# Feed-forward of a two-layer decoder step: the sample tile's projections share one PSUM bank

### What is the reference?

```python
def conv_ffn(h, w_up, conv_w, conv_b, w_down, prev):
    """up-projection -> causal depthwise conv (width 3) -> SiLU(a) * b -> down-projection."""
    L = h.shape[1]
    up = h @ w_up                                            
    ext = jnp.concatenate([prev.astype(up.dtype), up], axis=1)
    c = conv_b + conv_w[0] * ext[:, 0:L]
    for j in range(1, CONV_W):
        c = c + conv_w[j] * ext[:, j:j + L]
    a, b = jnp.split(c, 2, axis=-1)
    y = (jax.nn.silu(a) * b).astype(h.dtype)
    return y @ w_down, ext[:, L:]                            

# in each of the 2 layers, after the mixer and the cross-attention:
        h = rms_norm(x, p['norm_ffn'][l])
        ff, conv_state = conv_ffn(h, p['ffn_w_up'][l], p['ffn_conv_w'][l], p['ffn_conv_b'][l],
                                  p['ffn_w_down'][l], s_conv[l])
        x = x + ff
```

### What was edited?

For the sample tile, the up-projection's chunks are written side by side into one bank (2 x 4 chunks x 64 columns = 512), and so are the down-projection's eight output slices. TensorE takes a bank once for each of the two; the bank is free again after ScalarE's read of the last chunk, or VectorE's add. ScalarE's reads of the chunks wait for the last chunk's matmuls. The eight adds of 128x64 become one of 128x512 after the last output slice. The prompt tiles' code is the same.

```diff
--- before.py
+++ after.py
@@ -452,12 +452,21 @@
         g, ti = ffn_steps[si - 2] if si >= 2 else (0, 0)
         return ti if l == 1 and g == NG - 1 else None
 
+    def up_bank(l, si, j, half):
+
+        n, smp = tl512[ffn_steps[si][1]][1:]
+        col = (2 * j + half) * NS
+        return bank("ups", l, si)[:, col:col + NS] if smp else bank("up", l, si, j, half)[:, :n]
+
     def pe_ffn_up(l, si):
         g, ti = ffn_steps[si]
         s0, n, smp = tl512[ti]
         r = g % 2
+        gs = groups[g][1]
+        if smp:
+            take(("ups", l, si), turn(0, 8), cc0_ok.at(l, si, gs - 1, 1))
         for j, half, c, q in ffn_chunks(si):
-            ps = take(("up", l, si, j, half), turn(0, 8), cc0_ok.at(l, si, j, half))
+            ps = up_bank(l, si, j, half) if smp else take(("up", l, si, j, half), turn(0, 8), cc0_ok.at(l, si, j, half))
             pe.wait_ge(ld_wup[r].at(l, g, 1))
             pe.wait_ge(h_ok.at("f", l, ti))
             for k in range(KD):
@@ -473,8 +482,10 @@
         s0, n, smp = tl512[ti]
         r = g % 2
         gs = groups[g][1]
+        if smp:
+            take(("dns", l, si), turn(0, 8), xf_ok.at(l, si, KD - 1))
         for oc in range(KD):
-            ps = take(("dn", l, si, oc), turn(0, 8), xf_ok.at(l, si, oc))
+            ps = bank("dns", l, si)[:, NS * oc:NS * oc + NS] if smp else take(("dn", l, si, oc), turn(0, 8), xf_ok.at(l, si, oc))
             pe.wait_ge(ld_wdn[r].at(l, g))
             for j in range(gs):
                 pe.wait_ge(y_ok.at(l, si, j))
@@ -516,7 +527,7 @@
         s0, n, smp = tl512[ti]
         nseq, L = (NSEQ_S, LS) if smp else (1, n)
         for j, half, c, q in ffn_chunks(si):
-            ps = bank("up", l, si, j, half)
+            ps = up_bank(l, si, j, half)
             ev = f_ext[q % 4][:, :nseq * (L + 2)].rearrange("p (s l) -> p s l", s=nseq)
             pv = ps[:, :n].rearrange("p (s l) -> p s l", s=nseq)
             cv = f_cc[q % 4][:, :n].rearrange("p (s l) -> p s l", s=nseq)
@@ -524,7 +535,7 @@
                 o = ffn_order[q - 4]
                 act.wait_ge(tap0_ok.at(l, *o[:3]))
                 act.wait_ge(post_ok.at(l, *o[:3]))
-            act.wait_ge(up_ok.at(l, si, j, half))
+            act.wait_ge(up_ok.at(l, si, groups[g][1] - 1, 1) if smp else up_ok.at(l, si, j, half))
             act(A.copy(ev[:, :, 2:L + 2], pv)).then_inc(*ext_ok.done(l, si, j, half))
             if q >= 4:
                 act.wait_ge((silu_ok if half == 0 else y_ok).at(l, o[0], o[1]))
@@ -572,6 +583,13 @@
     def dve_ffn_down(l, si):
         g, ti = ffn_steps[si]
         s0, n, smp = tl512[ti]
+        if smp:
+            if g > 0:
+                dve.wait_ge(xf_ok.at(l, si - NTF, KD - 1))
+            dve.wait_ge(dn_ok.at(l, si, KD - 1))
+            xs = x[:, :, s0:s0 + NS]
+            dve(V.tensor_tensor(xs, xs, bank("dns", l, si).rearrange("p (k t) -> p k t", k=KD), ALU.add)).then_inc(*xf_ok.done(l, si, KD - 1))
+            return
         for oc in range(KD):
             if g > 0:
                 dve.wait_ge(xf_ok.at(l, si - NTF, oc))
```

### What did one profiled run look like?

How to read it: one execution, slowest core, us unless ns; L and a number is a source line. 1 busy time by engine, 2 the same in 40 slices (tenths; PEclk the granted TensorE clock), 3 DMA queues, 4 the chain that set the end, 5 groups by cost and what they waited for, 6 DMA issues and landing times.

```text
span 2615.7 us, 39023 instructions; the slowest of 8 cores (2590.7 to 2615.7 us)
## 1 busy us (share of the span) xinstructions
PE 2139.8 (82%) x14600; PEld 1155.3 (44%) x14772; DVE 1820.9 (70%) x3342; ACT 1364.5 (52%) x2572; POOL 529.7 (20%) x1205
## 2 busy tenths in 40 slices
PE   3788754478698899999978888886888899999984
PEld 2566522234344344444435656663344344444441
DVE  3666699874245989888985556543325798889896
ACT  3677561254234755555545565543333665555555
POOL 1244300000110222122211322311110222222211
PEclk9888975689799999999998989988979999999997
DMA  9111100426973330231235121134995303311103
GB/s 198 54 49 45 37 5 1 61 40 106 158 102 59 49 49 6 44 49 25 33 52 99 49 57 57 51 63 70 146 135 88 60 1 49 49 18 32 25 1 145
DMA packets 157374, 158.21 MB, mean 60 GB/s; under 512 B 9328, under 2 KB 128512, under 8 KB 157184
## 3 DMA queue, kind: packets, MB, share of 16 engines
q0 software_dynamic: 97296, 101.25, 27.2%
q1 hardware_dynamic: 59888, 54.45, 7.0%
HBM read 228.90 MB, written 28.02 MB: 98 GB/s over the span
## 4 chain that ended last, share of the span: by engine, by line
PE 47%; DVE 28%; ACT 10%; issue 7%; DMA 5%; POOL 2%; SPq 0%; DVEq 0%; POOLq 0%; ACTq 0%
PE bank L464 12%; PE bank L1232 8%; PE bank L481 7%; DVE s_cc L559 5%; PE bank L993 4%; DVE s_x L579 4%; PE bank L1634 3%; PE bank L841 3%; DVE s_cc L561 3%; DMA s_x_kt<-kTc 3%; PE bank L1277 3%; PE bank L326 2%; ACT s_x_sq L308 1%; DVE s_x_h L334 1%; DVE s_c_S L1372 1%
## 5 line engine op out<-in xcount | busy, mean ns | idle before, releaser
L464 PE MATMUL bank<-s_f_h,s_wup 128*128 128x512 bf16 (+1 forms) x3442 | 656.4, 347 | 52.0 <-DVE s_x L579 46.1
L464 PEld LDWEIGHTS bank<-s_f_h,s_wup 128*128 128x128 bf16 x3520 | 302.5, 99 | 399.5 <-DVE s_x L579 52.0
L528 ACT COPY s_ext<-bank 128x512 f32<-128x512 f32 (+1 forms) x440 | 222.5, 506 | 303.4 <-PE bank L464 303.2
L481 PE MATMUL bank<-s_yb,s_wdn 128*128 128x512 bf16 (+1 forms) x1748 | 335.3, 348 | 29.6 <-ACT s_cc L531 24.5
L559 DVE SCALAR_TENSOR_TENSOR s_cc<-s_ext,s_cw,s_cc 128x512 f32<-128x512 f32 (+1 forms) x440 | 287.5, 653 | 73.0 <-ACT s_cc L531 67.0
L531 ACT ACTIVATE s_cc<-bank,s_cb,s_cw 128x512 f32<-128x512 f32 (+1 forms) x440 | 312.4, 712 | 0.0
L561 DVE SCALAR_TENSOR_TENSOR s_cc<-s_ext,s_cw,s_cc 128x512 f32<-128x512 f32 (+1 forms) x440 | 289.7, 658 | 15.6
L437 POOL COPY s_tail<-s_ext 128x2 f32<-128x2 f32 x352 | 120.4, 342 | 710.4 <-ACT s_ext L528 709.8
L579 DVE TENSOR_TENSOR s_x<-s_x,bank 128x512 f32<-128x512 f32 (+1 forms) x480 | 247.1, 590 | 0.0
L481 PEld LDWEIGHTS bank<-s_yb,s_wdn 128*128 128x128 bf16 x1760 | 150.7, 99 | 207.3 <-ACT s_cc L531 33.8
L539 ACT ACTIVATE s_sa<-s_cc 128x512 f32<-128x512 f32 (+1 forms) x220 | 122.2, 555 | 124.3 <-DVE s_cc L561 124.0
(11 more groups left out here) (413 smaller groups left out, 3357.0 us busy)
## 6 DMA issues: line engine op xcount, KB each, us to landing
s_wup<-ffn_up POOLq DMA_DIRECT2D x20, 1024.0 KB, 13.4
s_x_kt<-kTc POOLq DMA_DIRECT2D x32, 512.0 KB, 20.1
s_x_vt<-vc POOLq DMA_DIRECT2D x32, 512.0 KB, 18.6
s_wdn<-ffn_dn POOLq DMA_DIRECT2D x10, 1024.0 KB, 21.4
s_x<-xT SPq DMA_DIRECT2D x8, 1024.0 KB, 25.8
s_wkv<-wkv POOLq DMA_DIRECT2D x8, 1024.0 KB, 22.2
s_c_sl<-st_gla SPq DMA_DIRECT2D x32, 256.0 KB, 3.0
gla_s<-s_c_sl SPq DMA_DIRECT2D x32, 256.0 KB, 2.2
```

The source lines that it names most:

```text
L464: i = pe(T.matmul(ps[:, :n], f_wup[r][:, k, half, 128 * j:128 * j + 128], f_h[ti][:, k, :], start=(k == 0), stop=(k == KD - 1)))
L481: i = pe(T.matmul(ps[:, :n], f_wdn[r][:, j, 128 * oc:128 * oc + 128], f_yb[si % 2][:, j, :n], start=(j == 0), stop=(j == gs - 1)))
L528: act(A.copy(ev[:, :, 2:L + 2], pv)).then_inc(*ext_ok.done(l, si, j, half))
```

### How long did it take before?

| | |
|---|---|
| time, three runs | 2608.1, 2612.62 (median), 2741.75 us |
| profiled execution, its own span (slowest core, 4) | 2615.7 us |
| spans of the 8 cores | 2590.7 to 2615.7 us |
| TensorE matmuls (PE) busy | 2139.8 us, 82% |
| VectorE (DVE) busy | 1820.9 us, 70% |
| ScalarE (ACT) busy | 1364.5 us, 52% |
| GpSimd (POOL) busy | 529.7 us, 20% |
| chain of waits: PE, DVE, ACT | 47%, 28%, 10% of the span |
| up-projection matmuls, L464 | 656.4 us busy, 52.0 us idle before, 46.1 of it until DVE L579 |
| down-projection matmuls, L481 | 335.3 us busy, 29.6 us idle before, 24.5 of it until ACT L531 |

### What happened to the run time?

Change in run time: -2.3%.

The changed kernel takes 2550.55 us (median of four runs, 2549.13 to 2552.68) against 2611.49 us: a ratio of 0.9768 with a 95% interval of 0.9755 to 0.9781, 2.3% faster. The profiled executions span 2550.9 us after and 2615.7 us before, 64.8 us apart.

The account below looks back on a forecast made before the run. TensorE was taken to bound the feed-forward (20.7 us per 512-column step, VectorE 19.6), except in the last group. Eight places of 6 us (48 us), last groups and tail made 50 to 54 us; 50 kept: 2562 us, range 2547 to 2592.

Parts of the forecast that it names:

- TensorE's waits of 0.67 and 3.04 us: Behind the sample's down-projection: 0.67 us for ScalarE's bank reads and 3.04 us for VectorE's late add all go.
- The slow matmuls behind the wait: Up-projection behind the 3.04 us wait: it takes 16.18 us against 13.98 otherwise; the slow start goes, about 2 us.
- VectorE has slack for a later start: Sample step: ScalarE starts the chunks late, some 0.6 us later for VectorE, which has that much slack before the next up-projection.
- The strongest way to be wrong: Next up-projection: VectorE, starting the sample later, holds it back, the clock drops there, time stays near 2610 us; no separate chance.
- The one wide add: VectorE, sample's down-projection: eight adds (1.13 us) become one, worth perhaps 0.6 us.
- The sum: Feed-forward, both layers: 48 us at full places plus last groups and tail, given as 50 to 54 us, 50 kept.
- 6 us at each of eight places: From one sample step to the next, four places per layer: 0.67 + 3.04 + 2 + about 0.3 us, 48 us altogether.
- the entry to the short last group: Last feed-forward group of each layer, two chunk pairs, VectorE the longer engine: gains 2 to 3 us per layer.
- the tail: The tail, counted after the entry to the short last group: gains under 1 us.
- The short waits in the sample's up-projection: Sample's up-projection: loses some 0.5 us of short waits; counted as about 0.3 us in the sum per place.

### Why was the prediction right, and what it mis-sized?

**Main cause.** The sample's down-projection, 64 columns of each of eight output slices, took all eight PSUM banks and held them until VectorE's add, which VectorE does only after the whole 512-column step that follows. With the sample in one bank, TensorE no longer waits there. The proof is a kernel with the instructions of the changed one in which the sample's down-projection takes the seven other banks too, unused: it took 2617.7 us, 1.0023 of the time before, and so lost the whole gain. With four banks held, TensorE asks for a held bank only after the add, and nothing was lost: the feed-forward stretch (the eight distances between sample steps and both last groups, added up) took 808.75 us, and 808.73 us with one.

**TensorE's waits of 0.67 and 3.04 us behind each sample step go: right.** From the start of the sample's down-projection to that of the next up-projection it was 4.98 us (1038.78 to 1043.76) and is 1.15 us (1029.40 to 1030.55). Over the eight places where a full group follows it fell by 3.82 to 4.36 us, 3.94 in the mean, since the second wait was 3.04 us at five of them and 3.21 to 3.56 us at three.

**The slow matmuls behind the wait go too, about 2 us per place: right.** Before, TensorE's granted clock over the stretch behind the wait was a mean of 0.62 of full speed; its lower level is 1.2 GHz, half of 2.4. It had been granted 1.00 up to the end of the wait. Granted clock is the third column from the end, for windows of the kernel before:

```profile
2434.00:2438.80 4.80, 1.16 (x33) 1.03 (x32) 4.56 (x10) 2.11 (x4) 3.30 (x6) 1.00 0.15 10
2438.80:2443.30 4.50, 4.43 (x13) 1.70 (x13) 1.56 (x8) 1.27 (x2) 0.30 (x2) 0.62 1.41 189
2443.30:2452.00 8.70, 8.65 (x41) 3.92 (x41) 7.02 (x10) 7.14 (x12) 1.91 (x10) 1.00 0.46 79
```

The changed kernel over the same place in a group stays at full speed:

```profile
1022.00:1028.00 6.00, 6.00 (x30) 2.72 (x28) 5.69 (x9) 5.00 (x9) 2.00 (x8) 1.00 0.00 0
1028.00:1033.00 5.00, 4.95 (x52) 2.77 (x51) 4.79 (x8) 3.74 (x7) 2.46 (x5) 1.00 0.00 0
1033.00:1040.00 7.00, 7.00 (x34) 3.16 (x33) 6.68 (x10) 5.19 (x9) 3.59 (x11) 1.00 1.11 155
```

From the start of that up-projection to the next sample step it was 64.17 us in the mean and is 61.94 us: the slow matmuls cost 2.23 us, from 0.88 to 3.75 us by place. The mean distance between sample steps fell by 6.84 us on the slowest core: 3.94 us by the waits, 2.23 us by the slow matmuls, 1.05 us by the sample's own up-projection, less 0.38 us given back in the step between. The Trainium skill, TensorE: Matmul & The Clock Gate, section "What's actually happening", says that the array's clock is gated by default and that activity releases it; the trace agrees, 0.62 behind the wait and 1.00 without one.

**VectorE has slack for a later start, so that nothing is given back: nearly right, 0.38 us per distance was.** The strongest way to be wrong was that VectorE, starting the sample later, would stop the next up-projection instead. It does so by 0.29 to 0.37 us in four of the eight full groups. In the kernel with the up-projection's half alone this wait, 0.37 to 0.41 us, and a longer one in the down-projection (0.87 us for 0.67) ate most of what the sample's faster up-projection gained: that kernel took 1.0002 of the time before (0.9975 to 1.0029). ScalarE's late start is the price of one bank: its first read came at 1008.62 us for an up-projection begun at 1006.55, against 1015.75 for one begun at 1015.32 before. VectorE, still busy with adds, passes on little of it: its first tap came 2.63 us after the up-projection's start (1009.18), before 2.35 us (1017.67). The Trainium skill, PSUM — Partial Sum Buffer, section "PSUM bank collisions raise a hardware error", asks for waits by bank and not by address, even for disjoint columns; by that rule ScalarE has to wait for the last chunk. No run here shows a collision.

**The one wide add was to save VectorE perhaps 0.6 us per sample step: it saves 0.45 us.** It takes 0.68 us for 1.13. Put back as eight narrow adds out of the one bank, the feed-forward stretch took 3.3 us more over both layers, 2.4 of them in the last groups. The Trainium skill, VectorE: DVE Perf Modes, section "The TRN2 errata — SBUF-src ops pay a fixed extra latency per instruction", says that a cost is paid per instruction and that many small tiles pay it each; the trace agrees, 0.14 us apiece for the eight of 64 columns, 1.13 us in all, and 0.68 us for the one of 512.

**The sum: right in mechanism, small in its terms.** The prediction added 6 us at each of eight places (48 us), 2 to 3 us per layer at the entry to the short last group and under 1 us in the tail. That makes 52 to 55 us; it wrote 50 to 54, kept 50 and gave 2562 us. Measured were 60.9 us and 2550.55 us. The term furthest off is the last group: it gave 5.42 and 3.60 us. There VectorE is the longer engine, and starving it had stood on the path directly (3.79 us before its first tap in the first layer, with slow matmuls behind TensorE's wait, and 2.37 us in the second, without). The distance fell by 6.84 us and not 6, 54.7 us in eight for 48; the waits and the slow matmuls are each 0.23 us over their terms. The short waits in the sample's up-projection were put at 0.3 us net: it became 1.05 us shorter (0.86 to 1.40), since each restart cost more than its idle time, and 0.38 us of it came back, which leaves 0.67 us. These are the figures of the slowest core in one execution each; over the eight cores the distance fell by 5.7 to 7.4 us. The tail gave 1.4 us. Keeping less than the low end of the sum was caution without a row behind it, and with it the prediction leaned to a gain within 2% (0.54) over one beyond it (0.44); the gain passed 2% clearly.

**What stays open.** Whether a ScalarE that starts per chunk, with the down-projection's one bank and the up-projection in two banks, would be faster than the changed kernel wasn't tried. What the up-projection's half gains alone is not shown: its ratio is 1.0002, and its trace lies within the cores of the kernel before.

### What carries over to other kernels?

A held buffer costs nothing until the next stage comes round to it: with four banks held until the late add there was no wait, with seven there were 0.75 and 1.67 us, and with eight 0.87 and 3.27 us. So a small tile that takes a whole rotation of banks can stop the engine although it fills an eighth of each. Ask for each producer when the bank that it takes next is released, and by which instruction in whose order. Packing a small tile into one bank pays when its reader is late, and hardly when the reader follows at once: here the up-projection's half showed no gain alone and about 5 us beside the other half. Price a wait of TensorE with what runs behind it: here 3.7 us of waiting drew 2 us of slow matmuls after it.

### What did the runs show of the hardware?

The sum of the idle time alone doesn't tell whether slow matmuls follow. Two waits of 0.75 and 1.67 us with eight 512-column matmuls between them left the granted clock at 1.00, as did waits of 0.54 and 2.46 us, 3.00 in all, with four small matmuls between them, in the last group of the kernel before (second layer). But one wait of 2.51 us was followed by a mean granted clock of 0.55 over 3.3 us, at 0.41 us a matmul; this is TensorE in the first layer's last group, in the kernel with eight narrow adds:

```profile
1301.68 2.46 PE L473 MATMUL bank<-s_f_h,s_wup 128*128 128x512 bf16 x6 [2.51 <-DVE s_x L599]
```

With 0.54 and 2.80 us at the same place of the first layer, the 8.5 us behind them were granted a mean of 0.80; behind waits of 3.04 and 3.27 us, the 4 to 4.6 us that followed had a mean of 0.60 to 0.63. For the kernel with seven banks held, over the two waits:

```profile
1036.00:1041.00 5.00, 3.90 (x45) 2.01 (x42) 4.74 (x7) 3.64 (x7) 3.12 (x6) 1.00 0.01 0
1041.00:1046.00 5.00, 3.60 (x17) 1.68 (x18) 3.07 (x5) 2.69 (x5) 1.39 (x6) 1.00 1.03 135
```

and for the kernel with eight held, the stretch before and behind its single wait of 3.27 us:

```profile
1045.00:1052.00 7.00, 3.16 (x41) 1.86 (x39) 6.65 (x10) 3.65 (x7) 3.63 (x9) 1.00 0.04 1
1052.40:1057.00 4.60, 4.60 (x14) 1.80 (x15) 0.18 (x1) 1.27 (x2) 0.31 (x2) 0.63 1.10 150
```

The length of the slow stretch varied: in the kernel before, the up-projection behind a wait of the same 3.04 us took 14.63 to 16.18 us, so it cost between 0.65 and 2.20 us over the usual 13.98; behind the one wait of 3.56 us it took 17.03 us. Holding seven banks instead of eight took the feed-forward stretch from 871.8 to 836.9 us, more than half of the way to 808.7 us.
